# Banded attention: which operand of the value product is the weights, and where the inverse sums are applied

## The edit

For the prompt tiles the turned probabilities (128 keys x 128 queries) become the weights and the values (128 keys x 64) stream by, one head after the other; the product has the queries on the partitions. The two products that spread the inverse sums are gone; instead VectorE scales each head's half by the inverse sum as a per-partition scalar into `tile_o`, TensorE transposes that tile two steps later as a chunk of its own in the ring of three banks, and VectorE copies it to `oT`. The sample steps compute as before.

```diff
--- before.py
+++ after.py
@@ -3393,7 +3393,7 @@
 
     def turned_blocks(t):
 
-        return 2 * blocks(t) + (t < NPT)
+        return 2 * blocks(t)
 
     def chunks(t):
         return -(-turned_blocks(t) // 4)
@@ -3405,14 +3405,15 @@
     chunk_of, engine_of = {}, []
     for g in range(NG):
         i, t, u = step(g)
-        if u == 1 and i:
-            chunk_of["out", i - 1, 0] = len(engine_of)
-            engine_of.append("dve")
         for n in range(chunks(t)):
             chunk_of["probs", g, n] = len(engine_of)
             engine_of.append("dve" if n == 1 else "act")
-    chunk_of["out", NPAIR - 1, 0] = len(engine_of)
-    engine_of.append("dve")
+        if g >= 2:
+            chunk_of["out", g - 2, 0] = len(engine_of)
+            engine_of.append("dve")
+    for g in (NG - 2, NG - 1):
+        chunk_of["out", g, 0] = len(engine_of)
+        engine_of.append("dve")
     place = [engine_of[:n + 1].count(engine_of[n]) for n in range(len(engine_of))]
 
     with e.stage() as ctx:
@@ -3425,13 +3426,14 @@
         biass = e.sb(ctx, "bias_samples", [P, 2, 2, KW])
         sc = e.sb(ctx, "minus_scores", [P, 2, KW])
         pr = e.sb(ctx, "probs", [P, 2, 2, KW])
-        prt = e.sb(ctx, "probsT", [P, 2, 11 * P])
+        prt = e.sb(ctx, "probsT", [P, 2, 10 * P])
         mn = e.sb(ctx, "minus_max", [P, 2, 2, 1])
         sm = e.sb(ctx, "prob_sum", [P, 2, 2, 1])
         rs = e.sb(ctx, "prob_sum_inv", [P, 2, 2, 1])
         vc = e.sb(ctx, "cache_v", [P, BS, NK, P])
         kct = e.sb(ctx, "cache_kT", [P, 2, BS, PAST])
         so = e.sb(ctx, "sample_o", [P, 2 * P])
+        to = e.sb(ctx, "tile_o", [P, 2, P])
 
         def two(name):
             return e.sem(ctx, f"{name}_a", f"{name}_b")
@@ -3514,33 +3516,30 @@
                                 m = mm(PS[rows, 2 * grp + n, 0:512 if n == 0 else P], q, k, start=True, stop=True)
                         m.then_inc(score_mm[grp], 1)
 
-            def out_turn(i):
-                chunk = chunk_of["out", i, 0]
-                wait_kept(pe, chunk - 3)
-                pe.wait_ge(o_kept, (i + 1) * STEPS)
-                for grp in range(2):
-                    m = pe.transpose(PS[:, bank(chunk), grp * P:(grp + 1) * P], so[:, grp * P:(grp + 1) * P], ident)
+            def out_turn(g):
+                chunk = chunk_of["out", g, 0]
+                if chunk >= 3:
+                    wait_kept(pe, chunk - 3)
+                pe.wait_ge(o_kept, g + 1)
+                if step(g)[1] < NPT:
+                    m = pe.transpose(PS[:, bank(chunk), 0:P], to[:, g % 2], ident)
+                else:
+                    for grp in range(2):
+                        m = pe.transpose(PS[:, bank(chunk), grp * P:(grp + 1) * P], so[:, grp * P:(grp + 1) * P], ident)
                 m.then_inc(chunk_turned, 1)
 
             def turn(g):
                 i, t, u = step(g)
                 n = blocks(t)
-                order = [(hp, j) for hp in range(2) for j in range(n)] + [("sums", 0)] * (t < NPT)
+                order = [(hp, j) for hp in range(2) for j in range(n)]
                 for at in range(0, len(order), 4):
                     chunk = chunk_of["probs", g, at // 4]
                     if chunk >= 3:
                         wait_kept(pe, chunk - 3)
                     for x, (hp, j) in enumerate(order[at:at + 4]):
-                        to = PS[:, bank(chunk), x * P:(x + 1) * P]
-                        if hp == "sums":
-                            pe.wait_ge(sum_inv, g + 1)
-                            for h in range(2):
-                                m = mm(to[h * HD:(h + 1) * HD], rs[:, g % 2, h, 0:1].broadcast_to((P, HD)), ident,
-                                       start=True, stop=True)
-                        else:
-                            if x == 0 or j == 0:
-                                pe.wait_ge(prob_exp[hp], g + 1)
-                            m = pe.transpose(to, pr[:, g % 2, hp, j * P:(j + 1) * P], ident)
+                        if x == 0 or j == 0:
+                            pe.wait_ge(prob_exp[hp], g + 1)
+                        m = pe.transpose(PS[:, bank(chunk), x * P:(x + 1) * P], pr[:, g % 2, hp, j * P:(j + 1) * P], ident)
                     m.then_inc(chunk_turned, 1)
 
             def product_v(g):
@@ -3554,12 +3553,11 @@
                 if u == 0:
                     pe.wait_ge(v_in[s], (i // 2 + 1) * 16)
                 if t < NPT:
-                    for j in range(n):
-                        for hp in range(2):
+                    for hp in range(2):
+                        for j in range(n):
                             at = block_of(t, hp, j)
-                            m = mm(PS[hp * HD:(hp + 1) * HD, 7, u % 2 * P:(u % 2 + 1) * P],
-                                   vh[:, s, t + 1 - n + j, hp * HD:(hp + 1) * HD], prt[:, g % 2, at * P:(at + 1) * P],
-                                   start=(j == 0), stop=(j == n - 1))
+                            m = mm(PS[:, 7, u % 2 * P + hp * HD:u % 2 * P + (hp + 1) * HD], prt[:, g % 2, at * P:(at + 1) * P],
+                                   vh[:, s, t + 1 - n + j, hp * HD:(hp + 1) * HD], start=(j == 0), stop=(j == n - 1))
                 else:
                     pe.wait_ge(vc_in, (i + 1) * (16 * BS))
                     for grp in range(2):
@@ -3579,13 +3577,13 @@
                 i, t, u = step(g)
                 if g + 1 < NG:
                     scores(g + 1)
-                if u == 1 and i:
-                    out_turn(i - 1)
                 if g < NG:
                     turn(g)
+                if g >= 2:
+                    out_turn(g - 2)
                 if g:
                     product_v(g - 1)
-            out_turn(NPAIR - 1)
+            out_turn(NG - 1)
 
         @block.scalar
         def _(act):
@@ -3676,7 +3674,6 @@
                 for hp in range(2):
                     dve.wait_ge(prob_exp[hp], g + 1)
                 if g >= 2:
-                    dve.wait_ge(chunk_turned, chunk_of["probs", g - 2, chunks(step(g - 2)[1]) - 1] + 1)
                     dve.wait_ge(o_kept, g - 1)
                 v.reciprocal(rs[:, g % 2], sm[:, g % 2]).then_inc(sum_inv, 1)
 
@@ -3693,23 +3690,30 @@
 
                 i, t, u = step(g)
                 dve.wait_ge(o_mm, g + 1)
+                dve.wait_ge(sum_inv, g + 1)
                 if t < NPT:
-                    at = 2 * blocks(t)
-                    wait_kept(dve, chunk_of["probs", g, at // 4])
-                    v.tensor_tensor(oT[:, i, t * P:(t + 1) * P], PS[:, 7, u % 2 * P:(u % 2 + 1) * P],
-                                    prt[:, g % 2, at * P:(at + 1) * P], ALU.mult).then_inc(o_kept, 1)
+                    if g >= 2:
+                        dve.wait_ge(chunk_turned, chunk_of["out", g - 2, 0] + 1)
+                    for hp in range(2):
+                        c_ = slice(u % 2 * P + hp * HD, u % 2 * P + (hp + 1) * HD)
+                        m = v.tensor_scalar(to[:, g % 2, hp * HD:(hp + 1) * HD], PS[:, 7, c_], rs[:, g % 2, hp, 0:1], None,
+                                            ALU.mult)
+                    m.then_inc(o_kept, 1)
                 else:
                     if i:
-                        dve.wait_ge(chunk_turned, chunk_of["out", i - 1, 0] + 1)
-                    dve.wait_ge(sum_inv, g + 1)
+                        dve.wait_ge(chunk_turned, chunk_of["out", g - STEPS, 0] + 1)
                     for grp in range(2):
                         m = v.tensor_scalar(so[:, grp * P:(grp + 1) * P], PS[:, 7, (2 + grp) * P:(3 + grp) * P],
                                             rs[:, g % 2, grp, 0:1], None, ALU.mult)
                     m.then_inc(o_kept, 1)
 
-            def keep_out(i):
-                chunk = chunk_of["out", i, 0]
+            def keep_out(g):
+                i, t, u = step(g)
+                chunk = chunk_of["out", g, 0]
                 dve.wait_ge(chunk_turned, chunk + 1)
+                if t < NPT:
+                    v.tensor_copy(oT[:, i, t * P:(t + 1) * P], PS[:, bank(chunk), 0:P]).then_inc(kept["dve"], 1)
+                    return
                 for hp in range(2):
                     r = slice(hp * HD, hp * HD + HD)
                     m = v.tensor_copy(oT[r, i, LP:T].rearrange("p (b q) -> p b q", b=BS),
@@ -3735,17 +3739,17 @@
                 if g + 1 < NG:
                     reduce(g + 1, 0)
                     reduce(g + 1, 1)
-                if u == 1 and i:
-                    keep_out(i - 1)
                 if g < NG:
                     keep(g)
+                if g >= 2:
+                    keep_out(g - 2)
                 if g:
                     keep_o(g - 1)
                 if g + 1 < NG:
                     invert(g + 1)
                 if u == 5 and i + 1 < NPAIR:
                     streams(i + 1)
-            keep_out(NPAIR - 1)
+            keep_out(NG - 1)
 
 
 
```

## What the kernel has to compute

```python
def one(args):                      # one chunk c of 64 queries
    c, qb = args
    kb = lax.dynamic_slice_in_dim(kp, c * CHUNK, C_BAND, axis=1)
    vb = lax.dynamic_slice_in_dim(vp, c * CHUNK, C_BAND, axis=1)
    valid = (c * CHUNK - C_PAST + kj) >= 0
    s = jnp.einsum('bqhd,bkhd->bhqk', qb, kb).astype(jnp.float32) * (hd ** -0.5) + bias
    p = jax.nn.softmax(jnp.where(valid, s, -jnp.inf), axis=-1).astype(vb.dtype)
    return jnp.einsum('bhqk,bkhd->bqhd', p, vb)
```

## Baseline

| | |
|---|---|
| time, median of 3 runs | 3425.53 us (3425.0 to 3436.65) |
| profiled execution, its own time | 3429.44 us |
| its span | 3427.8 us |
| TensorE matmul busy (PE) | 3270.7 us, 95% |
| TensorE weight load busy (PEld) | 3053.0 us, 89% |
| VectorE / ScalarE / GpSimd busy | 1315.6 / 718.0 / 1030.7 us |
| attention stage | about 2193 to 2452 us of the span |

### One profiled run, no edit

How to read it: one execution, slowest core, us unless ns; L and a number is a source line. 1 busy time by engine, 2 the same in 40 slices (tenths; PEclk the granted TensorE clock), 3 DMA queues, 4 the chain that set the end, 5 groups by cost and what they waited for, 6 DMA issues and landing times. The chain is left out here.

```text
span 3427.8 us, 62773 instructions
## 1 busy us (share of the span) xinstructions
PE 3270.7 (95%) x26834; PEld 3053.0 (89%) x26834; DVE 1315.6 (38%) x1724; ACT 718.0 (21%) x1238; POOL 1030.7 (30%) x675
## 2 busy tenths in 40 slices
PE   7999978888799999999999999999999999999997
PEld 6978857777799999999999997677799999999997
DVE  5640045656543333333335100266533333333333
ACT  3212133334321000000002001366421000000004
POOL 3452044443203233222224341011233232222223
PEclk9999978999899999999999999999999999999999
DMA  6222143334612111111110233465311111111101
GB/s 203 78 83 83 50 128 94 120 110 156 227 39 72 37 37 37 43 55 43 43 37 30 93 104 124 160 212 185 106 46 59 37 37 43 38 54 43 43 24 56
DMA packets 277229, 279.97 MB, mean 82 GB/s; under 512 B 24328, under 2 KB 236897, under 8 KB 276024
## 3 DMA queue, kind: packets, MB, share of 16 engines
q1 hardware_dynamic: 269912, 250.98, 22.5%
q0 software_dynamic: 7136, 26.35, 2.5%
HBM read 208.48 MB, written 70.90 MB: 82 GB/s over the span
## 5 line engine op out<-in xcount | busy, mean ns | idle before, releaser
L391 PE MATMUL PS<-hT_high,w_split_tiles 128*128 128x384 f32 x5856 | 1188.8, 335 | 2.6 <-DVEq L1278 2.2
L391 PEld LDWEIGHTS PS<-hT_high,w_split_tiles 128*128 128x128 f32 x5856 | 1029.1, 188 | 4.2 <-POOLq L1144 2.5
L391 PE MATMUL PS<-hT_low,w_split_tiles 128*128 128x384 f32 x2928 | 665.3, 334 | 0.0
L391 PE MATMUL PS<-ffn_act_split,w_down_split 128*128 128x384 f32 x3024 | 530.3, 335 | 5.7 <-issue 4.9
L391 PEld LDWEIGHTS PS<-ffn_act_split,w_down_split 128*128 128x128 f32 x3024 | 526.4, 188 | 6.6 <-issue 5.2
L391 PEld LDWEIGHTS PS<-hT_low,w_split_tiles 128*128 128x128 f32 x2928 | 522.5, 188 | 0.0
L821 DVE TENSOR_TENSOR xT<-xT,PS 128x1152 f32<-128x1152 f32 x168 | 227.4, 1354 | 290.3 <-PE PS L391 290.3
L571 POOL CAST w_split_tiles<-w_raw_tiles 128x1024 fp32r<-128x1024 f32 x44 | 46.9, 1066 | 438.6 <-PE PS L391 321.6
L571 POOL CAST w_split_tiles<-attention_oT 128x1024 fp32r<-128x1024 f32 x42 | 43.7, 1040 | 334.7 <-PE PS L391 313.1
L761 ACT CAST ffn_act_split<-ffn_room 128x1152 fp32r<-128x1152 f32 x22 | 25.5, 1161 | 483.2 <-PE PS L391 347.8
L761 ACT CAST ffn_act_split<-attention_oT 128x1152 fp32r<-128x1152 f32 x22 | 25.5, 1161 | 478.5 <-PE PS L391 347.8
(11 more groups left out here) (448 smaller groups left out, 4769.9 us busy)
## 6 DMA issues: line engine op xcount, KB each, us to landing
w_raw_tiles<-in_ffn_w_gu_dram SPq DMA_DIRECT2D x44, 512.0 KB, 3.9
attention_oT<-in_ffn_w_gu_dram SPq DMA_DIRECT2D x44, 512.0 KB, 3.9
cache_kT<-kT_dram SPq DMA_DIRECT2D x8, 2048.0 KB, 11.7
cache_v<-in_cache_c_v_dram SPq DMA_DIRECT2D x64, 256.0 KB, 4.7
ffn_room<-in_ffn_w_down_dram SPq DMA_DIRECT2D x11, 1024.0 KB, 6.0
attention_oT<-in_ffn_w_down_dram SPq DMA_DIRECT2D x11, 1024.0 KB, 5.9
rest_dram<-w_raw_tiles SPq DMA_DIRECT2D x36, 256.0 KB, 2.1
w_raw_tiles<-in_c_w_qkv_dram POOLq DMA_DIRECT2D x18, 512.0 KB, 4.6
```

The costliest lines, as they stand in the source:

```text
L391: m = nc.tensor.matmul(PS[:, banks + j, 0:GN], wl if p == 2 else wh, sl if p == 1 else sh, start=(n == 0 and p == 0), stop=(n == last and ...
```

## Forecast, written ahead of the run

The prediction took TensorE's instruction stream to bound the attention stage. Its terms, +53 us value product, -19 us sums removed, +7 us transposes and +6 us waits, summed to +47 us, giving 3471 us, range 3456 to 3488.

## On the chip

New time over old: 1.014, so slower.

The changed kernel takes 3479.93 us (median of 3, 3476.56 to 3481.16) against 3425.53 us. The ratio is 1.014, with a 95% interval of 1.0123 to 1.0157: slower by 42 to 54 us.

What follows compares the result with a forecast made beforehand.

Steps and rivals of the forecast that it cites:

- The stage is as long as TensorE's stream of instructions: Attention stage: TensorE busy 255.75 of 259 us, VectorE and ScalarE with 90 us to spare; added TensorE work adds to the whole.
- Halving the moving columns saves nothing, since the weight load sets the pace: Value product of prompt tiles: 128-column weights slow 960 instructions from 53 to 108 ns each, about +53 us.
- Removed: the sums and part of the stop ahead of them: Attention, 64 tiles: 256 sums instructions gone, 14 us, and part of the 0.17 us stop, some 5 us: -19 us.
- Added: 64 transposes and a wait of each for its bank: New output transposes: 64 at 107 ns, +7 us, plus 0.1 us average wait for ScalarE's first-chunk copy, +6 us.
- The sum: Whole attention change: 53 - 19 + 7 + 6 = +47 us, less a little that now hides waits elsewhere.
- Wide loads hide behind the matmuls and the pace stays at 53 ns: Rival on the value product: only the sums' removal counts, about 3416 us; chance of any faster result 0.02.

## Looking back

### Why the prediction was right

What decided the outcome: before, the two heads' fp32 products ran side by side in the two 64-column halves of TensorE's array, two recorded instructions every 110 ns. After, every product has 128-column weights, takes the whole array, and the next starts 111.5 ns later. As a mean over a full tile that is 111.5 ns an instruction instead of 52.3, +57 us on a TensorE that is the limit of the whole attention stage.

Three runs show the parts. In the kernel before with the heads one after the other, still with 64-column weights, the instructions inside a head came 109 ns apart and the stage grew from 258.9 to 287.5 us: 28.6 of the 43.0 us without any wide load, though where one head ends and the other begins some instructions still ran side by side. In the changed kernel the width of the weights sets the pace: with only half of each turned block as weights it fell to 58 ns and the stage from 301.9 to 263.1 us, and with twice the streamed columns under the full-width weights it stayed 111.5 ns. With the old product put back alone into the changed kernel the time was the old one, ratio 0.9999 (0.9985 to 1.0013).

**"The stage is as long as TensorE's stream of instructions": held.** TensorE matmuls are busy 297.9 of the stage's 301.9 us after the change, and VectorE's 25 us of further work cost nothing that a run shows. The Trainium skill (Perfetto Trace Analysis, Identifying the Most-Contended Engine) holds matmul busy time a poor measure of the room left and points, beside the share of the peak arithmetic, to the busy share of the weight loads. The trace agrees in part: matmul busy was 99% of the stage before and 99% after, and told nothing of the loss; weight-load busy went from 183 of 259 us (71%) to 236 of 302 us (78%), and even the 78% doesn't say that the loads now set the pace.

**"Halving the moving columns saves nothing, since the weight load sets the pace", +53 us: held, measured +57.** The pace was taken as 53 ns before and 108 after; it is 52.3 and 111.5. The row of an earlier stage with the same form, 112 ns, had been the better figure than the mean drawn from it and from the transposes. The prediction gave the 52 ns beside "weights of 64 columns" and no other reason. They alone don't give that pace: one head at a time, with the same weights, takes 109 ns. The price came out all the same, because both paces were read from rows and not derived from the width. The Trainium skill (TensorE: Matmul & The Clock Gate, LDWEIGHTS) gives a load as its columns / 1.2 ns whatever the rows, by estimate 107 ns for 128 columns and 53 for 64; the runs show 111.5 and 58 ns with 64 columns streamed, a little above.

**"Removed: the sums and part of the stop ahead of them", -19 us: held in kind, measured -28.** The two sums products and the stop ahead of them took 0.33 us a tile, -21 us. The prediction passed over a second stop, behind the product: before, TensorE stood 0.17 us between the last load of the product and the next scores, after the change 0.06, -7 us. With half-width weights and 64 streamed columns it was 0.07 us as well, so this gain comes mainly from streaming half the columns. How the first stop went was misread as well: it belonged to the change of tile form from 128\*128 to 128\*64 and not to the sums. With the old product behind the new transpose it stayed, and the rest of the change alone then left the stage at 260.3 us, +1.4, where the prediction's terms gave -6. So the gain of the first stop isn't separable: only a full-width product gets it.

**"Added: 64 transposes and a wait of each for its bank", +13 us: held, measured +15.** TensorE waited for ScalarE's copy in 39 of 64 tiles, 10.2 us in all; where it waited, transpose and wait took 0.33 us, elsewhere 0.08.

**The sum**, +47 us, was +44 by these terms and +43.0 by the stage's length in the trace. The ratio gives +42 to +54 us. The time of 3479.93 us lies 9 us above the forecast of 3471 and inside 3456 to 3488. The sum lies this close partly by luck, since the terms were off by +4, -9 and +2 us; and in the profiled executions 7.7 us had come up before attention began, in stages that the change doesn't touch.

**"Wide loads hide behind the matmuls and the pace stays at 53 ns", 3416 us:** didn't come. The wide loads stay 111.5 ns apart with 64 streamed columns and with 128 alike.

What stays open: no run tells apart whether two products with 128 streamed columns follow each other at 109 ns because they use the same half of the array or because they write the same place in PSUM. An order of the changed product in which the heads take turns wasn't tried, nor were turned probabilities as weights in slices of 64 queries that take turns on the two halves.

### What to carry to other kernels

Before you exchange weights and streamed operand of small fp32 products, ask whether two of them run side by side now, and whether they still will. Here a recorded instruction with 64-column weights and 128 streamed columns took 109 ns by itself, nearly as long as the reverse with its 111.5; it cost half because the other head's ran beside it, in the other half of the array. Let such narrow products take turns on the two halves: that order alone was worth 28.6 us. The form that a change will have can be priced from any stage that already runs it. A mean distance can hide pairs, so compare rows of different counts, or open narrow windows, before you give it a cause. Count the changes of tile form in TensorE's stream, since each was a stop here, of 0.06 to 0.17 us around the value product: an operation that is removed takes its stop along only if its neighbours then have one form.

### What the runs showed of the hardware

| weights, columns | streamed columns | neighbours in | ns from start to start | attention, us |
|---|---|---|---|---|
| 64 | 128 | halves in turn (before) | two every 110 (mean 52.3) | 258.9 |
| 64 | 128 | the same half | 109 inside a head (mean 89) | 287.5 |
| 64 | 64 | the same half | 58 | 263.1 |
| 128 | 64 | the full array (changed) | 111.5 | 301.9 |
| 128 | 128 | the full array | 111.5 | 305.3 |

In one half of the array 64 more streamed columns cost 51 ns (58 to 109), under full-width weights nothing. Either a load or a stream of 128 columns holds a recorded instruction at 109 to 112 ns, and the two together cost no more than one.

A change of tile form costs a stop whose length follows the instruction ahead of it. From 128\*64 to 64\*128 it was 0.17 us behind 128 streamed columns and 0.07 us behind 64 (the half-width run: loads end at 2215.24, the next begins at 2215.31). From 128\*128 to 64\*128 it was 0.12 us behind 128 streamed columns and 0.06 us behind 64. The Trainium skill (TensorEngine Tiling (Array Packing), Key Properties) says that a change of tiling mode drains TensorE; the trace agrees and adds the price.
